# Four more norm statistics per layer in rounded form (nine in all), and VectorE's query work placed ahead of its selection steps

## The edit

Statistics from index 3 (mqst0) to index 11 are now made from two parts: mqst0, dqst1, mqst1 and dkst0 join the five that were so before, in each of the two layers. ScalarE makes a rounded copy of those squares, VectorE their low part. VectorE's products for the queries (mla_turn, mla_queries) and all low parts of squares in units 9 to 12 move from behind the selection steps of their unit to ahead of them.

```diff
-FIRST_PART, N_PARTS = 7, 5
+FIRST_PART, N_PARTS = 3, 9
 ...
                 def mla_q_stat(h):
-                    if norm_index(f"mqst{h}") < FIRST_PART:
-                        stat(l, f"mqst{h}", ones[0:QK, 0:QK], sq_of(f"mqst{h}")[0:QK], QK)
-                        return
                     pe.wait_ge(*blk_ready.at(0, 0))
                     stat_parts(l, f"mqst{h}", ones_r[0:QK, 0:QK], QK).then_inc(*B.on_fill(f"mqst{h}"))
 ...
-                stat(l, "dqst1", blk, sq_of("dqst1"))
+                stat_parts(l, "dqst1", blk_r[:]).then_inc(*B.on_fill("dqst1"))
 ...
-                stat(l, "dkst0", blk, sq_of("dkst0"))
+                stat_parts(l, "dkst0", blk_r[:]).then_inc(*B.on_fill("dkst0"))
 ...
-                    sq = square if norm_index(f"mqst{h}") < FIRST_PART else square_high
-                    sq(f"mqst{h}", B[f"mq{h}"][0:QK, :], slice(0, QK), wait=B.filled(l, f"mq{h}"))
+                    square_high(f"mqst{h}", B[f"mq{h}"][0:QK, :], slice(0, QK), wait=B.filled(l, f"mq{h}"))
 ...
-                        square("dqst1", dqr[:, 1], wait=B.freed(l, "dq1"))
+                        square_high("dqst1", dqr[:, 1], wait=B.freed(l, "dq1"))
 ...
-                        square("dkst0", dkn[:, 0], wait=B.freed(l, "dk0"))
+                        square_high("dkst0", dkn[:, 0], wait=B.freed(l, "dk0"))
 ...
+                def queries_of(u):
+                    if 10 <= u <= 13:
+                        mla_queries(u - 10)
+                    if 9 <= u <= 12:
+                        mla_turn(u - 9)
+                        square_low(f"mqst{u - 9}", slice(0, QK))
+                    if u == 9:
+                        square_low("dqst1")
+                    if u in (10, 11):
+                        square_low(f"dkst{u - 10}")
 ...
                     if u == 9:
-                        mla_turn(0)
                         dsa_queries(0)
                     if u == 10:
-                        mla_queries(0)
-                        mla_turn(1)
                         dsa_queries(1)
                     if u == 11:
-                        mla_queries(1)
-                        mla_turn(2)
-                        square_low("mqst2", slice(0, QK))
                         dsa_keys(0)
-                        square_low("dkst1")
                     if u == 12:
-                        mla_queries(2)
-                        mla_turn(3)
-                        square_low("mqst3", slice(0, QK))
                         dsa_keys(1)
                     if u == 13:
-                        mla_queries(3)
-
 ...
                     evacuations(u)
 ...
+                    queries_of(u)
                     select_steps(done, per_slot.get(u, 0))
                     done += per_slot.get(u, 0)
                     tasks(u)
```

## What the kernel has to compute

```python
def rms_norm(x, gain):
    xf = x.astype(jnp.float32)
    y = xf * lax.rsqrt(jnp.mean(xf * xf, axis=-1, keepdims=True) + RMS_EPS)
    return (y * gain.astype(jnp.float32)).astype(x.dtype)

q_d = rms_norm(heads(d_q, DSA_HEADS), dsa_q_norm)     # dqst0, dqst1
k_d = rms_norm(heads(d_k, DSA_HEADS), dsa_k_norm)     # dkst0, dkst1
q_m = rms_norm(q_m, mla_q_norm)                       # mqst0 to mqst3
k_m = rms_norm(jnp.concatenate([k_nope, k_rope], axis=-1), mla_k_norm)   # mkst0, mkst1
...
_, idx = lax.top_k(score, top_k)                      # the selection steps
```

## The kernel as it stood

| | |
|---|---|
| median of three runs | 1244.68 us |
| the profiled execution, its own time | 1245.98 us |
| its span in the profile | 1244.2 us |
| granted TensorE clock, mean | 0.998 |
| TensorE busy, whole span | 1232.3 us, 99% |
| VectorE busy, whole span | 757.9 us, 61% |
| 78 to 125 us (layer 0, units 10 to 15) | TensorE 46.90, VectorE 40.81, ScalarE 27.02, GpSimd 25.49 us busy of 47 |
| 125 to 160 us (layer 0, later units) | TensorE 35.00, VectorE 33.72 us busy of 35 |
| VectorE idle ahead of its first operation of the attention stage, layer 1 | 6.51 us |

### Its profile

The page is one execution under the profiler, slowest core; times in us unless marked ns, Lnnn a source line. Parts: engine busy times, 40 slices in busy tenths (PEclk is TensorE's granted clock), DMA queues, the critical chain, the costliest instruction groups (busy, mean ns, idle before and its releaser), DMA issues.

```text
span 1244.2 us, 17723 instructions
## 1 busy us (share of the span) xinstructions
PE 1232.3 (99%) x5952; PEld 973.4 (78%) x5952; DVE 757.9 (61%) x1229; ACT 534.4 (43%) x869; POOL 232.9 (19%) x156
## 2 busy tenths in 40 slices
PE   8999999999999999999999999999999999999998
PEld 7767876788888888888886678757888888888887
DVE  6788978644544554544758899685445445445444
ACT  5675448644223224224437653595442242232331
POOL 1035430020120110210520544201202102002002
PEclk9999999999999999999999999999999999999999
DMA  6312220024223223223222222101223223222323
GB/s 232 102 51 68 73 81 2 23 97 132 87 99 100 96 91 101 101 84 101 101 87 84 68 68 85 52 2 51 85 101 102 85 102 101 89 97 100 100 96 108
DMA packets 30721, 108.37 MB, mean 87 GB/s; under 512 B 3536, under 2 KB 3536, under 8 KB 30672
## 3 DMA queue, kind: packets, MB, share of 16 engines
q1 hardware_dynamic: 29520, 103.82, 24.9%
q0 software_dynamic: 432, 2.86, 0.6%
q10 hardware_dynamic: 720, 1.07, 0.3%
HBM read 105.64 MB, written 2.10 MB: 87 GB/s over the span
## 4 chain that ended last, share of the span: by engine, by line
PE 92%; DVE 3%; ACT 3%; issue 1%; DMA 1%; ACTq 0%; DVEq 0%
PE bank L957 19%; PE bank L955 19%; PE bank L956 19%; PE bank L564 6%; PE bank L565 6%; PE bank L566 6%; PE bank L587 2%; PE bank L585 2%; PE bank L586 2%; PE bank L837 1%; PE bank L849 1%; PE bank L600 1%; PE bank L864 1%; PE bank L711 1%; PE bank L815 1%
## 5 line engine op out<-in xcount | busy, mean ns | idle before, releaser
L1010 ACT ACTIVATE wh<-raw 128x1024 fp32r<-128x1024 f32 x191 | 201.7, 1056 | 371.4 <-PE bank L957 246.5
L1341 DVE TENSOR_TENSOR wl<-raw,wh 128x1024 fp32r<-128x1024 f32 x161 | 248.0, 1540 | 76.9 <-ACT wh L1010 76.9
L955 PE MATMUL bank<-hh,wl 128*128 128x512 f32 x512 | 200.0, 391 | 0.0
L955 PE MATMUL bank<-xmh,wl 128*128 128x512 f32 x512 | 199.3, 389 | 0.0
L957 PE MATMUL bank<-hl,wh 128*128 128x512 f32 x512 | 199.2, 389 | 0.0
L957 PE MATMUL bank<-xml,wh 128*128 128x512 f32 x512 | 199.2, 389 | 0.0
L956 PE MATMUL bank<-xmh,wh 128*128 128x512 f32 x512 | 199.2, 389 | 0.0
L956 PE MATMUL bank<-hh,wh 128*128 128x512 f32 x512 | 199.2, 389 | 0.0
L529 POOL TENSOR_TENSOR x<-x,rsb 128x512 f32<-128x512 f32 x62 | 82.0, 1322 | 587.3 <-DVE rsb L1772 587.3
L1761 DVE TENSOR_TENSOR sqb<-tf 128x512 f32<-128x512 f32 x64 | 44.3, 692 | 180.9 <-ACT hh L1305 180.9
L564 PE MATMUL bank<-xgh,wl 128*128 128x512 f32 x368 | 151.6, 412 | 2.8 <-DVE xgl L1354 2.8
(11 more groups left out here) (231 smaller groups left out, 1677.2 us busy)
## 6 DMA issues: line engine op xcount, KB each, us to landing
raw<-in_stream SPq DMA_DIRECT2D x191, 512.0 KB, 3.3
out_y<-x SPq DMA_DIRECT2D x8, 256.0 KB, 3.8
x<-in_x ACTq DMA_DIRECT2D x4, 256.0 KB, 7.1
x<-in_x SPq DMA_DIRECT2D x4, 256.0 KB, 7.1
con<-in_consts POOLq DMA_DIRECT2D x1, 976.5 KB, 5.1
par<-in_params POOLq DMA_DIRECT2D x1, 916.0 KB, 5.2
par<-in_params POOLq DMA_DIRECT2D x1, 896.0 KB, 6.7
raw<-in_stream SPq DMA_DIRECT2D x2, 256.0 KB, 3.9
```

What stands on the lines that cost most here:

```text
L955: pe.matmul(B.t[s][:], wl[:, s, n_block(k)], src_h[:, k], start=(k == 0), stop=False)
L1010: act.activation(wh[:, s], raw[:, s], ACT.Copy).then_inc(hi_ready.sem, 1)
L1341: vec.tensor_tensor(wl[:, s], raw[:, s], wh[:, s], ALU.subtract).then_inc(lo_ready.sem, 1)
```

## Measured

Slower: a run takes 0.73% more time than it did.

The changed kernel takes 1253.48 us (median of five runs, 1251.98 to 1257.28) against 1244.69 us (1244.66 to 1244.80): ratio 1.0073, 95% interval 1.0055 to 1.009. It is 8.8 us slower, and its runs scatter over 5.3 us where those of before agree within 0.14 us. The execution in the profile took 1252.07 us, with a span of 1250.3 us.

A forecast was written before the change was run, and what follows sets the result against it. TensorE was taken as the bound in units 10 to 15. Terms 0.25 + 0.5 - 0.1 gave 0.65 us per layer, 1.3 us in all, hence 1243.3 us, between 1241.8 and 1244.8.

The forecast's parts named there:

- A float32 statistic costs TensorE 0.86 us: Behind units 10 and 11: two rounded passes save 0.40 us per statistic, 0.80 us per unit, if TensorE never waits.
- Behind unit 10 the low parts come late: Behind unit 10: dqst1's passes end near 83.7 in place of 83.92, giving back 0.25 of 0.80 us.
- dkst0's low part falls beside GpSimd's decay products: Behind unit 11: the low part runs slower beside GpSimd; 0.3 us taken off, leaving 0.5 us gained.
- The wait ahead of dkst1 stays: Ahead of dkst1: the wait remains, as its squares come after ScalarE's work behind the same group.
- about 0.5 us late at mkst0: At mkst0: VectorE, with 2.8 us more per layer, runs late; about 0.1 us lost in the mean case.
- The strongest way to the other side: Units 12 to 14: VectorE falls behind, TensorE waits 1 us or more at mkst0 and mkst1; about 1246 us; slower 0.06.

## Afterwards

### Why the prediction was wrong

It forecast 1243.3 us, between 1241.8 and 1244.8 (its own sum, 1244.68 less 1.3, is 1243.4); the kernel takes 1253.48. **The main cause** is contention between VectorE and GpSimd: with the new order alone, and not one operation more, the kernel took 1252.45 us and VectorE was busy 9.2 us longer; with GpSimd's operations in units 9 to 12 cut to 8 columns, the changed kernel took 1242.91 us, 1.07 us less than the kernel before with the same cut. An operation of VectorE with 512 columns and both tensor inputs in SBUF that starts while GpSimd's tensor operation holds the way ends 0.54 to 0.56 us after it; alone it takes 0.69 to 0.75. It works the other way too: where VectorE had started first, GpSimd's record is the long one (a scaling in the kernel before took 2.29 us, from 106.47, and ended 1.16 us after the second of two VectorE operations that it met, which kept their 0.69 and 0.74 us). The Trainium skill, page "SBUF — State Buffer", section "Who interferes with whom", states that a VectorE instruction with two SBUF inputs contends with a GpSimd instruction that reads SBUF; the section "Summary: rules for kernel authors" of the same page states that the second one to issue blocks until the first finishes. The trace agrees with both, by the two figures above.

The forecast added gains behind units 10 and 11 and took off a small wait later: 0.65 us gained per layer, where 3.58 us were lost in layer 0. Below, the time behind or in a unit is read from the first matmul of that unit to the first of the next. Point by point:

- *A float32 statistic costs TensorE 0.86 us, two rounded passes 0.46, so 0.80 us less behind each of units 10 and 11.* Right: with GpSimd's operations cut those stages took 8.10 and 8.13 us with the change and 8.90 and 8.92 without.
- *Behind unit 10 the low parts come late and 0.25 us is gained.* Nearly right: 0.14 us.
- *Behind unit 11 dkst0's low part falls beside GpSimd's decay products, and 0.5 us is left of the gain.* The meeting was foreseen, its size not. I took 0.3 us off; products of queries ahead of it met GpSimd as well (one took 1.95 us for 0.75, another 1.47 for 0.69), the two low parts took 2.57 us, TensorE reached mqst1's passes 0.3 us late and stopped for 0.97 us ahead of dkst0's: 0.77 us lost in place of 0.5 gained.
- *The wait ahead of dkst1 stays.* It went, and that stage took 0.36 us less.
- *VectorE has 2.8 us more to do per layer and is about 0.5 us late at mkst0, which costs 0.1 us.* This is the step that failed, by 3.2 of the 4.2 us per layer between forecast and measurement. I counted the added work, and let every operation that changed its place keep the duration that it had in its old one. Before, the selection steps, which GpSimd does not slow (next fence: a maximum over 384 columns took 0.55 us beside it; the replacement behind it 0.54 us), stood in GpSimd's stretch, and the products behind them mostly where it was idle. The new order swapped them. VectorE lost some 9 us over both layers, mqst3's low part ended at 109.29 us with its unit over at 107.8 (before, it was done at 106.9, with the unit ending at 108.6), and TensorE stopped 1.47 us: 1.68 us lost in that stage, and 1.63 in the next.
- *The strongest way to the other side: waits of 1 us or more at mkst0 and mkst1, 1246 us.* The right mechanism, one unit too late and too small. By the forecast's own terms four waits of 1 us less the 1.5 us gained make 1247, not 1246. The wait is at mqst3, and the clock was left out: behind the stop it fell to 1.2 GHz in both layers of the profiled execution, and unit 14 paid 1.63 us.

The place that was swapped, in the trace of the kernel before (VectorE and GpSimd behind unit 10, then mqst3's low part):

```profile
83.59 2.64 POOL L500 TENSOR_TENSOR wl<-raw,wh 128x1024 fp32r<-128x1024 f32 x1 [4.19 <-ACT wh L1010]
84.64 0.55 DVE L1418 MAX8 m<-sel 128x8 f32<-128x384 f32 x1
...
86.81 0.69 DVE L1455 TENSOR_TENSOR qT<-tf,rsb 96x512 f32<-96x512 f32 x1
...
106.24 0.69 DVE L1431 TENSOR_TENSOR sql<-sqb,sqh 96x512 fp32r<-96x512 f32 x1
```

The sum per layer is then -0.14 + 0.77 - 0.36 + 1.68 + 1.63 = 3.58 us, 7.2 us in all, of the 7.4 us between the profiled execution (1252.07) and the median of before.

The scatter is probably the same mechanism. With the order alone, one execution had both outcomes: behind the same 1.47 us stop the clock fell in layer 1 and not in layer 0, and the layer with the full clock lost 1.9 us more, as its unit 14 ended when GpSimd's next operation could still get ahead of mkst0's low part (3.25 us of stop). That the slower runs of the changed kernel, 1253.5 and up, are such executions fits in size, and for two of them in the clock: the mean granted clock was 0.997 in the two fastest (1251.98 and 1252.07) and 0.999 at 1253.48 and 1253.90, as one fall fewer would leave. The slowest, 1257.28, had 0.995, so the clock was down for longer than in the fastest. It is not shown, as no profile of one of them was taken. What sets whether the clock falls behind a given stop stays open.

The four added statistics alone, in the old order, do not escape: 1256.76 us. There TensorE waited 1.78 us for a low part that stood behind selection steps, and 2.71 us for the next, as a product ahead of it met GpSimd and took 2.91 us in place of 0.74. Given these statistics the new order was worth 3.3 us. Without them it costs 7.7.

### What to carry to other kernels

Before you move an operation of VectorE, write down what GpSimd does at the new place and how many of the operation's inputs lie in SBUF; a duration read at the old place does not move with it. The maximum, the replacement and operations that read one of their inputs from PSUM are what to put beside GpSimd, and what TensorE waits for is what to keep away from it. And where two engines meet by timing, a gain upstream can cause a worse meeting further down: look at the next point where they come close before you count a wait as saved.

### What the runs showed of the hardware

- A stop of TensorE of some 1.5 us was followed by a granted clock of 0.50, 1.2 GHz, for about 3.4 us in three of four cases (both layers of the changed kernel, one of two with the order alone). A stop of 3.25 us was met by such a fall in both layers of the changed kernel with six matmuls put ahead of mqst3's passes, and by none in layer 0 of the order alone (the stage behind it 7.89 us, as before). A stop of 0.97 us was followed by none in either layer.
- VectorE's operations with one input in PSUM kept their time inside one of GpSimd's: an evacuation 0.69 us (at 84.04 us of the profile before, with GpSimd busy from 83.59 to 86.23), the turn of a query 0.76 us (at 88.41 us after the change, with GpSimd busy from 87.91 to 91.22). In units 9 to 15 only those with both tensor inputs in SBUF grew. Elsewhere in the trace one input was enough for a wait, and two were not always: early in layer 0 of the changed kernel a plain copy from SBUF to SBUF that began inside a memset of GpSimd took 1.59 us (from 15.23 us) and ended 0.27 us after it, where another run shows 0.58 us. With GpSimd's work cut, a sum of two SBUF inputs kept its 0.69 us inside a memset (from 15.49 us, the memset from 15.05 to 17.14).
- Filling the 1.47 us stop with matmuls kept the clock up in unit 14 (5.87 us for its matmuls in place of 7.49), and made the kernel 5.4 us slower.
